# A recurrent decoder layer with 32 experts on one core: moves beside the last expert products and a final norm by tiles

## The chip, the cores and the metric

One core of one Trainium2 chip runs the kernel. The metric is the device time of one execution in microseconds (us), given as the median of the runs. TensorE is PE in the profile (PEld its weight loads), VectorE DVE, ScalarE ACT, GpSimd POOL, SyncE SP. SP computes nothing here and issues transfers.

## The reference, cut to what matters

One layer works on 288 tokens of width 1024: 256 of a prompt and 32 new ones of 8 sequences (8 x 4, "the samples"). A mixer of recurrent heads comes first, then a norm, then the mixture of experts and a gated embedding, and a last norm. The reference has depth 1; what lies at the end is:

```python
x = _layernorm(DEEPNORM_ALPHA * x + mix, ln1_g[l], ln1_b[l])
ple = jax.nn.sigmoid(x @ w_ple_gate[l]) * (p[l] @ w_ple_proj[l])
ffn = _moe(x, w_router[l], b_router[l], w_gate[l], b_gate[l], w_up[l], b_up[l],
           w_down[l], b_down[l])
x = _layernorm(DEEPNORM_ALPHA * x + ffn + ple, ln2_g[l], ln2_b[l])
```

`_moe` sends each token to its 4 best experts of 32. An expert is three matrices of 1024 x 1024 in float32 (gate, up, down; 4 MB each): `((up + 1) * glu) @ w_down + b_down`, where `glu = gate * sigmoid(1.702 * gate)`, gate and up clamped. All weights are float32, and all 32 experts are computed.

## The kernel before, in words

Tokens lie in three tiles: 0 and 1 are the prompt's rows (128 x 1024 each, `xs`), 2 the samples', kept as `xq` of 128 x 256: four quarters of the 1024 columns, 32 rows each, one below another.

The experts are worked off in 16 pairs, p = 0 to 15. Each expert of a pair has 64 slots for tokens, so a pair fills 128 rows. For each pair there are three stages, gate(p), up(p), down(p). A stage is a call of `products` (L1227): 8 steps k over the contraction, two halves of 512 output columns, two experts, so 32 PE products (all at L1240), in the order k, half, expert. After each k it calls a function that puts other PE work between the products: `beside_gate`, `beside_up`, `beside_down` (L1158). What lies there:

- `combine_split` (L1216), in the next pair's gate stage: the shares of a pair go back to the tokens, in five units (`UNITS`, two column halves for each prompt tile, one unit for the samples). DVE adds them to `xs` and `xq` and counts that in the semaphore `cb_added`, five for each pair.
- `ple_product(n, u)` (L1107), the embedding: for n = 0 to 7 one k step of `x @ w_ple_gate` beside down(5) to down(12); n = 8, which the code calls KT, is `p @ w_ple_proj` (L1129), in five units u. It lies beside up(14) (`PLE_LAST = 14`). Behind it come ACT's sigmoid, DVE's `ple_take` (a pass for each unit) and `add_embeds` (three passes), which makes x whole and counts that in `x_whole`.
- `x_to_bank(n)` (L1204): a product with an identity that puts a unit of x into a PSUM bank (`X_BANKS`), so that the shares of the last two pairs can be added up in that bank.

The last six stages are gate(14), up(14), gate(15), up(15), down(14), down(15). Units 2 and 3 of `x_to_bank` (tile 1) come at the end of up(15), 0 and 1 in down(14), 4 in down(15), where `combine_split` for pair 14 runs as well. After down(15), `combine_unit` (L1225) adds the last pair's shares: five units, in the order 0, 2, 1, 3, 4 (`LAST_UNITS`); ACT copies the first half of pair 15's y, DVE the second.

Weights come in parts. A part is half of a stage (k = 0 to 3, or 4 to 7), two loads of 2 MB, one for each expert (`unit_load`, L451), into 6 places of SBUF that hold three parts (tiles `ring` and `four`). SP issues all of them in one order that is written out by hand: a part's load is issued when PE has counted that it is done with the part that lay in these places before. The last two stages, down(14) and down(15), are loaded in transfers of 1 MB, two k steps of one expert each (`two_steps`, L454), and PE waits for them at k = 0, 2, 4 and 6. In down(15) `halves_last` changes the order at the end: first half of k = 6, first half of k = 7, then the second halves of both.

POOL issues the few loads that aren't weights of experts: `b_down` (L662, 128 KB, about 286 us in), then the embedding's weights in loads of 512 KB (`ple_w`, L671, two buffers), and at the end the last norm's gain and bias, `ln2_g` and `ln2_b` (L675, L676, 512 KB each, broadcast over 128 rows, into the buffers of `ple_w`), once the last weights have landed.

The last norm: DVE takes statistics of each unit as PE ends it (L2385), spreads those of the samples' quarters over a small PE product, and then treats tile 0, tile 1 and the samples one after another with `norm_stats` and `norm_apply`: (x - mean) * gain (L1798), reciprocal of the root that ACT took (L1800), times that, plus bias (L1807). Gain and bias of the samples (`ln_q`) are copied by ACT from `ln2_g` and `ln2_b` in eight pieces (`copy_quarters`). SP stores a tile when it is done (L552), the samples' in four stores of 32 KB (L555).

A loop for extra blocks (`extra > 0`, for experts with more than 64 tokens) stands behind; with these inputs it isn't taken.

Of the kernel before, what the change touches and what calls it, by code (L numbers as in the profile page):

```python
# [36 lines left out]
PLE_PAIR0, PLE_LAST = 5, 14  # L37
# [7 lines left out]
LAST_UNITS, X_BANKS = (0, 2, 1, 3, 4), (0, 1, 6, 7, 4)  # L45
# [72 lines left out]
def trunk_step(nc, a, o):  # L118
# [16 lines left out]
    with ExitStack() as ctx:  # L135
# [283 lines left out]
        def _(sp):  # L419
# [129 lines left out]
            for i, (_, r) in enumerate(TILES):  # L549
                sp.wait_ge(S["x_norm"], 7 + i)  # L550
                if i < 2:
                    sp.dma_start(y_dst[i], xs[:, i, :]).then_inc(S["y_out"], 16)  # L552
                else:
                    for q, y in enumerate(quarters(y_dst[2])):
                        sp.dma_start(y, xq[q * NS:(q + 1) * NS, :]).then_inc(S["y_out"], 16)  # L555
            sp.wait_ge(S["y_out"], 16 * 6)
# [3 lines left out]
        def _(pool):  # L560
# [120 lines left out]
        def _(pe):  # L681
# [428 lines left out]
            def ple_product(n, u):  # L1110
# [4 lines left out]
                if u == 0:  # L1115
# [3 lines left out]
                    pe.wait_ge(S["cb_added"], 5 * (PLE_PAIR0 + n if n < KT else PLE_LAST))  # L1119
# [42 lines left out]
            def beside_down(p, k):  # L1162
# [5 lines left out]
                if PLE_PAIR0 <= p < PLE_PAIR0 + KT and 1 <= k <= 5:  # L1168
# [59 lines left out]
            def products(p, bank0, lhs, w, sel_p, after_k, done, halves_last=False):  # L1228
# [21 lines left out]
                for k in range(KT):  # L1250
# [16 lines left out]
                    for half in range(2):  # L1267
                        if halves_last and k == KT - 2 and half == 1:
                            continue
                        if halves_last and k == KT - 1 and half == 1:  # L1270
                            one_half(k - 1, 1)
# [1186 lines left out]
```

## Time and profile before

| | |
|---|---|
| runs, us | 1199.97, 1199.58, 1199.9; median 1199.9 |
| profiled execution, span | 1199.7 us |
| PE busy | 1128.7 us, 94% |
| DVE, ACT, POOL busy | 33%, 17%, 5% |
| moved | 442.20 MB, mean 369 GB/s |
| chain that ended last | PE 62%, DMA 26%, DVE 7% |
| mean granted TensorE clock | 0.987 |

The profile is of one execution, and its span is 0.2 us below the median of the runs. "Busy" counts an engine's instructions, not what it waits for. The chain that ended last is followed backwards from the last instruction: at each step to what released it, or to the instruction before it on its engine; a piece "issue" is time in which the engine waited for nothing that the profile shows. "SPq" is the issue of a transfer, whose own time to landing is a piece "DMA". PEclk is the granted clock as a share of full speed, 1.00 being 2.4 GHz.

### The profile page before, as it was taken

Reading aid. Unit: us, or ns where it says so; the run is one execution under the profiler, and the core shown is the slowest. Engines: PE = TensorE matmul, PEld = TensorE weight load, DVE = VectorE, ACT = ScalarE, POOL = GpSimd, SP = SyncE. Lnnn points to the kernel's source line nnn. Section 1 sums busy time; section 2 is a strip of 40 time slices with the busy share of each in tenths; the row PEclk is TensorE's granted clock in tenths of the full one; section 3 lists DMA queues with packets and bytes.
Section 4 is the critical chain, followed back from the end, with each engine's and each line's share of the span. In section 5 each row is a group of like instructions: output and inputs, shape, how many; then the busy total and the mean of one; then the engine's idle time right before and its main releaser. Section 6 shows DMA issues by size and latency. Waiting matters only on the chain.

```text
span 1199.7 us, 13344 instructions
## 1 busy us (share of the span) xinstructions
PE 1128.7 (94%) x5741; PEld 476.1 (40%) x5756; DVE 401.0 (33%) x626; ACT 208.3 (17%) x390; POOL 57.2 (5%) x69
## 2 busy tenths in 40 slices
PE   6899999999999999999999999999999999999996
PEld 5677775644333332333333333333333333232331
DVE  6976445642222123222222222222222322212213
ACT  4345332511010110010101010101010101020011
POOL 2200241200000000000000000000000000000000
PEclk9999999999999999999999999999999999999998
DMA  9652227699999999999999999999999999999994
GB/s 318 209 178 70 71 75 249 273 361 414 428 429 428 428 429 428 428 428 429 413 430 428 429 426 430 427 429 426 428 423 430 421 430 426 428 428 428 411 423 155
DMA packets 44636, 442.20 MB, mean 369 GB/s; under 512 B 5104, under 2 KB 5536, under 8 KB 18464
## 3 DMA queue, kind: packets, MB, share of 16 engines
q1 hardware_dynamic: 39712, 425.67, 85.0%
q0 software_dynamic: 4864, 15.64, 4.1%
q8 instruction: 48, 0.79, 0.3%
q14 instruction: 12, 0.10, 0.0%
HBM read 436.56 MB, written 4.73 MB: 368 GB/s over the span
## 4 chain that ended last, share of the span: by engine, by line
PE 62%; DMA 26%; DVE 7%; issue 1%; ACT 1%; SPq 1%; POOL 1%; DVEq 0%
PE ps L1240 39%; DMA four<-in_w_up 20%; PE ps L734 6%; DMA four<-in_w_gate 5%; PE ps L1125 3%; PE ps L1007 2%; DVE y_s L2271 2%; PE ps L1180 1%; PE ps L1216 1%; PE ps L762 1%; PE ps L1283 1%; DVE h_s L2267 1%; DMA V<-in_p_sample 1%; PE ps L1129 1%; PE ps L1234 1%
## 5 line engine op out<-in xcount | busy, mean ns | idle before, releaser
L1240 PE MATMUL ps<-ring,hTe 128*64 128x512 f32 x688 | 207.0, 599 | 5.1 <-issue 5.1
L1240 PE MATMUL ps<-four,xTe 128*64 128x512 f32 x608 | 181.4, 611 | 10.2 <-DMA four<-in_w_up 10.2
L1240 PE MATMUL ps<-ring,xTe 128*64 128x512 f32 x400 | 128.9, 598 | 1.4 <-DMA four<-in_w_gate 1.4
L734 PE MATMUL ps<-xT,ring 128*128 128x288 f32 x448 | 117.7, 420 | 5.0 <-ACT rows L1447 2.4
L1240 PE MATMUL ps<-four,xTe1b 128*64 128x512 f32 x352 | 112.5, 600 | 8.7 <-DMA four<-in_w_up 8.7
L1240 PEld LDWEIGHTS ps<-ring,hTe 128*64 128x64 f32 x688 | 59.1, 136 | 122.5 <-issue 122.0
L1240 PE MATMUL ps<-four,hTe 128*64 128x512 f32 x256 | 106.6, 599 | 0.0
L734 PEld LDWEIGHTS ps<-xT,ring 128*128 128x128 f32 x448 | 86.1, 196 | 31.2 <-issue 3.0
L2267 DVE TENSOR_SCALAR h_s<-ps 128x512 f32<-128x512 f32 x32 | 21.8, 683 | 193.5 <-PE ps L1240 193.5
L1240 PEld LDWEIGHTS ps<-four,xTe 128*64 128x64 f32 x608 | 51.2, 139 | 79.6 <-issue 79.4
L2239 DVE TENSOR_TENSOR xs<-xs,ps 128x512 f32<-128x512 f32 x56 | 38.5, 687 | 117.6 <-PE ps L1216 117.6
L1240 PE MATMUL ps<-four,xTe1a 128*64 128x512 f32 x272 | 68.8, 624 | 5.3 <-DMA four<-in_w_gate 5.3
L1240 PE MATMUL ps<-ring,xTe1b 128*64 128x512 f32 x160 | 68.1, 601 | 2.9 <-DMA four<-in_w_up 1.9
L2244 DVE SCALAR_TENSOR_TENSOR y_s<-ps,slot_gate,z 128x1024 f32<-128x1024 f32 x15 | 19.3, 1284 | 132.1 <-ACT z L1447 132.1
L1240 PEld LDWEIGHTS ps<-ring,xTe 128*64 128x64 f32 x400 | 35.7, 136 | 65.2 <-issue 65.2
L1447 ACT ACTIVATE h_s<-g_s 128x1024 f32<-128x1024 f32 x16 | 16.9, 1056 | 250.9 <-DVE g_s L2257 250.9
L1240 PE MATMUL ps<-ring,xTe1a 128*64 128x512 f32 x240 | 57.6, 597 | 0.0
L1216 PE MATMUL ps<-z,OT 128*32 128x256 bf16 (+1 forms) x345 | 53.5, 327 | 2.4 <-issue 2.4
L1180 PE MATMUL ps<-OH,xb 128*128 128x256 bf16 (+1 forms) x432 | 53.0, 267 | 1.3 <-DVE OH L2208 1.3
L1180 PEld LDWEIGHTS ps<-OH,xb 128*128 128x128 bf16 x432 | 37.5, 101 | 29.7 <-issue 25.9
L2285 DVE TENSOR_TENSOR ple<-ple,ps 128x512 f32<-128x512 f32 x32 | 22.0, 687 | 78.1 <-PE ps L1125 66.6
L1240 PEld LDWEIGHTS ps<-four,xTe1b 128*64 128x64 f32 x352 | 31.1, 136 | 39.4 <-issue 39.4
(446 smaller groups left out, 1087.5 us busy)
## 6 DMA issues: line engine op xcount, KB each, us to landing
four<-in_w_gate SPq DMA_DIRECT2D x44, 2048.0 KB, 17.6
ring<-in_w_down SPq DMA_DIRECT2D x41, 2048.0 KB, 15.8
four<-in_w_up SPq DMA_DIRECT2D x33, 2048.0 KB, 15.9
ring<-in_w_up SPq DMA_DIRECT2D x31, 2048.0 KB, 15.1
ring<-in_w_gate SPq DMA_DIRECT2D x18, 2048.0 KB, 12.6
four<-in_w_down SPq DMA_DIRECT2D x13, 2048.0 KB, 18.0
ring<-in_w_in SPq DMA_DIRECT2D x28, 512.0 KB, 5.7
ring<-in_w_down SPq DMA_DIRECT2D x10, 1024.0 KB, 16.3
```

What stands on the lines that cost most here:

```text
L734: last = mm(ps[:, bank, 0:NT], w, xT[:, k, :], start=k == 0, stop=k == KT - 1)
L1007: last = mm(out, (HA if k < H else HB)[:, k % H, t0:t0 + r], w[:, c], start=k == 0, stop=k == KT - 1)
L1125: last = mm(out, xT2[n % 2][:, t0:t0 + r], ple_w[n % 2][:, c], start=True, stop=True)
L1180: mm(out, xb[:, i, q, cols_k], OH[:, i, c0:c0 + w], start=i == 0 and q == 0, stop=False)
L1216: last = mm(out, ot[:, t0:t0 + r], z[q][:, c], start=q == 0 and bank is None, stop=q == 2 and bank is None)
L1240: last = mm(ps[64 * q:64 * q + 64, bank0 + half, :], lhs(k, q), weights(stage, k, q)[:, half * 512:(half + 1) * 512], start=w == 2 and k = ...
L1447: return nc.scalar.activation(out, in_, func, **kw)
L2239: tt(x, x, ps[:, CB_BANKS[n], 0:512 if i < 2 else QW], ALU.add).then_inc(S["cb_added"], 1)
L2244: stt(y_s[:, :], ps[:, 4:6, :].rearrange("p b n -> p (b n)"), slot_gate[:, p % 3:p % 3 + 1], z[0][:, :], ALU.mult, ALU.subtract).then_inc( ...
L2267: ts(h_s[:, c], ps[:, 2 + half, :], LIMIT, -LIMIT, ALU.min, ALU.max).then_inc(S["u_ok"], 1)
L2271: stt(by_row(y_s[:, :])[:, 64 * half:64 * half + 64, :], h_s[:, c].rearrange("r (p k) -> r p k", k=KT), 1.0, g_s[:, c].rearrange("r (p k) ...
L2285: last = tt(sum_, sum_, new, ALU.mult if n == KT else ALU.add)
```

## The change

Four things change.

1. Embedding's product KT goes from beside up(14) to beside down(13) (k = 1 to 5), with the sigmoids, `ple_take` and `add_embeds` that hang on it.
2. `x_to_bank(2)` and `(3)` go from the end of up(15) to k = 5 of up(14), behind waits for `x_whole` and for the adds of pair 13.
3. The weights of down(15) for k = 6 and 7 come in four loads of one k step (512 KB) and no longer in two of two steps; PE waits for k = 6 and k = 7 apart. `halves_last` goes, and the last combine units run in the order 0 to 4.
4. The last norm: DVE takes tile 0's mean and first pass between the statistics of units 1 and 2. Tile 1's second pass is cut in two halves, stored apart. One reciprocal serves all three tiles. The samples' tile goes over ACT (Identity with scale and shift, from PSUM), POOL (times gain, plus bias), and ACT issues its four stores. The gain and bias in the samples' form come from eight loads of 32 KB that POOL issues right behind `b_down`; ACT's eight copies go.

```diff
-PLE_PAIR0, PLE_LAST = 5, 14
+PLE_PAIR0 = 5
...
-LAST_UNITS, X_BANKS = (0, 2, 1, 3, 4), (0, 1, 6, 7, 4)
+X_BANKS = (0, 1, 6, 7, 4)
...
@@ SP @@
                     for half in range(2):
+                        if (late, part, half) == (LATE_STAGES - 1, 1, 1):
+                            continue
                         for q in range(2):
...
+            for k in (6, 7):
+                for q in range(2):
+                    src = w_two[2][2 * LAST + q, 3]
+                    sp.dma_start(place_at(fill_of(len(STAGES) - 1, 1, q))[:, k - 4, :], src[:, (k - 6) * D:(k - 5) * D]
+                                 ).then_inc(slot_full[LATE_HALVES[-1][1][q]] if k == 6 else two_full[q], 16)
...
-            for i, (_, r) in enumerate(TILES):
-                sp.wait_ge(S["x_norm"], 7 + i)
-                if i < 2:
-                    sp.dma_start(y_dst[i], xs[:, i, :]).then_inc(S["y_out"], 16)
-                else:
-                    for q, y in enumerate(quarters(y_dst[2])):
-                        sp.dma_start(y, xq[q * NS:(q + 1) * NS, :]).then_inc(S["y_out"], 16)
-            sp.wait_ge(S["y_out"], 16 * 6)
+            for n, (i, c) in enumerate(((0, slice(0, D)), (1, slice(0, 512)), (1, slice(512, D)))):
+                sp.wait_ge(S["x_norm"], 7 + n)
+                sp.dma_start(y_dst[i][:, c], xs[:, i, c]).then_inc(S["y_out"], 16)
+            sp.wait_ge(S["y_out"], 16 * 7)
@@ POOL @@
+            pool.wait_ge(S["x_norm"], 6)
+            for n, v in enumerate(("ln2_g", "ln2_b")):
+                for q in range(4):
+                    pool.dma_start(ln_q[q * NS:(q + 1) * NS, n, :],
+                                   a[v][0][q * QW:(q + 1) * QW].partition_broadcast(NS)).then_inc(S["ln3_in"], 16)
...
-                pool.wait_ge(slot_full[LATE_HALVES[-1][1][q]], 64)
+                pool.wait_ge(two_full[q], 48)
...
-            pool.wait_ge(S["ln3_in"], 32)
+            pool.wait_ge(S["ln3_in"], 160)
+            pool.wait_ge(S["ln_std"], 10)
+            nc.gpsimd.tensor_tensor(xq[:, :], xq[:, :], ln_q[:, 0, :], ALU.mult).then_inc(S["rest_ok"], 1)
+            pool.wait_ge(S["rest_ok"], 3)
+            nc.gpsimd.tensor_tensor(xq[:, :], xq[:, :], ln_q[:, 1, :], ALU.add).then_inc(S["xq_done"], 1)
@@ PE @@
-                if PLE_PAIR0 <= p < PLE_PAIR0 + KT and 1 <= k <= 5:
+                if PLE_PAIR0 <= p <= PLE_PAIR0 + KT and 1 <= k <= 5:
...
+                    elif stage == len(STAGES) - 1 and k == 7:
+                        for q in range(2):
+                            pe.wait_ge(two_full[q], 48)
...
-                if p == PLE_LAST and 1 <= k <= 5:
-                    ple_product(KT, k - 1)
-                if p == LAST and k == KT - 1:
+                if p == LAST - 1 and k == 5:
                     pe.wait_ge(S["x_whole"], 3)
+                    pe.wait_ge(S["cb_added"], 5 * (LAST - 1))
                     x_to_bank(2)
                     x_to_bank(3)
...
-                     beside_last_down, S["y_mm"], True)
+                     beside_last_down, S["y_mm"])
...
-            for n in LAST_UNITS:
+            for n in range(5):
@@ ACT @@
-                    if p == PLE_LAST:
+                    if p == PLE_PAIR0 + KT:
...
-            act.wait_ge(S["ln3_in"], 32)
-            copy_quarters(ln2_g, ln2_b)
...
+            act.wait_ge(S["ln_var"], 10)
+            f(xq[:, :], summed(2), ACT.Identity, scale=mv[:, 2, 3:4], bias=mv[:, 2, 2:3]).then_inc(S["ln_std"], 1)
+            act.wait_ge(S["xq_done"], 1)
+            for q, y in enumerate(quarters(y_dst[2])):
+                act.dma_start(y, xq[q * NS:(q + 1) * NS, :]).then_inc(S["y_out"], 16)
@@ DVE @@
-            for m, n in enumerate(LAST_UNITS):
-                dve.wait_ge(S["cb_mm"], 5 * LAST + m + 1)
+            def first_mean():
+                return nc.vector.bn_aggr(mv[:, 0, 0:2], lns[:, 0, :, :].rearrange("p q s -> p (q s)"))
+            def centred(i):
+                return stt(xs[:, i, :], summed(i), mv[:, i, 0:1], ln2_g[:, :], ALU.subtract, ALU.mult)
+            for n in range(5):
+                dve.wait_ge(S["cb_mm"], 5 * LAST + n + 1)
                 step(nc.vector.bn_stats(lns[:, n // 2, n % 2, :], x_unit(n)))
+                if n == 1:
+                    dve.wait_ge(S["ln3_in"], 160)
+                    step(first_mean())
+                    step(centred(0))
...
-            dve.wait_ge(S["ln3_in"], 32)
-            for i in range(3):
-                norm_stats(i, 7 + i)
-            for i in range(3):
-                norm_apply(i, 7 + i)
+            dve.sem_inc(S["ln_var"], 1)
+            norm_stats(1, 8)
+            dve.wait_ge(S["ln_var"], 8)
+            step(centred(1))
+            norm_stats(2, 9)
+            dve.wait_ge(S["ln_std"], 9)
+            step(nc.vector.reciprocal(mv[:, :, 3:4], mv[:, :, 2:3]))
+            stt(xs[:, 0, :], xs[:, 0, :], mv[:, 0, 3:4], ln2_b[:, :], ALU.mult, ALU.add).then_inc(S["x_norm"], 1)
+            stt(mv[:, 2, 2:3], mv[:, 2, 0:1], -1.0, mv[:, 2, 3:4], ALU.mult, ALU.mult).then_inc(S["ln_var"], 1)
+            for half in range(2):
+                c = slice(half * 512, (half + 1) * 512)
+                stt(xs[:, 1, c], xs[:, 1, c], mv[:, 1, 3:4], ln2_b[:, c], ALU.mult, ALU.add).then_inc(S["x_norm"], 1)
```

How the instructions stand. On PE before, at the start of up(14) (L1234 is the bias, L1240 the products of experts, `ring` and `four` the places of weights, L1129 the embedding's product from `pT` and the two buffers of `ple_w`):

```order
L1234 MATMUL ps<-bias_125,sel_127 128x512 x2
L1240 MATMUL ps<-ring,xTe1a 64x512 x8
L1129 MATMUL ps<-ple_w_171,pT 128x512
L1129 MATMUL ps<-ple_w_172,pT 128x512
L1240 MATMUL ps<-ring,xTe1a 64x512 x4
L1129 MATMUL ps<-ple_w_171,pT 128x512
L1129 MATMUL ps<-ple_w_172,pT 128x512
L1240 MATMUL ps<-ring,xTe1a 64x512 x4
```

Now, inside down(13) (line numbers of the changed kernel: L1256 are the products of experts, L1145 the embedding's; `hTe` is the input of a down stage):

```order
L1256 MATMUL ps<-ring,hTe 64x512
L1256 MATMUL ps<-four_138,hTe 64x512
L1145 MATMUL ps<-ple_w_171,pT 128x512
L1145 MATMUL ps<-ple_w_172,pT 128x512
L1256 MATMUL ps<-ring,hTe 64x512
L1256 MATMUL ps<-four_138,hTe 64x512
L1256 MATMUL ps<-ring,hTe 64x512
L1256 MATMUL ps<-four_138,hTe 64x512
L1145 MATMUL ps<-ple_w_171,pT 128x512
L1145 MATMUL ps<-ple_w_172,pT 128x512
```

The five units have gone from between products that read `xTe1a`, up(14)'s input, to between products that read `hTe`, two stages earlier on PE.

On PE before, where up(15) ends and down(14) begins (L1204 is `x_to_bank`, `cf` holds the identity; L1283 are transposes):

```order
L1240 MATMUL ps<-ring,xTe1b 64x512
L1240 MATMUL ps<-four_138,xTe1b 64x512
L1204 MATMUL ps<-xs,cf 128x512 x2
L1240 MATMUL ps<-ring,hTe 64x512 x8
L1283 MATMUL ps<-cf,y_s 128x128 x8
L1240 MATMUL ps<-ring,hTe 64x512 x8
```

Now, in up(14), behind k = 5 (L1220 is `x_to_bank`):

```order
L1256 MATMUL ps<-four_139,xTe1b 64x512
L1256 MATMUL ps<-four_137,xTe1b 64x512
L1256 MATMUL ps<-four_139,xTe1b 64x512
L1220 MATMUL ps<-xs,cf 128x512 x2
L1256 MATMUL ps<-four_137,xTe1b 64x512
L1256 MATMUL ps<-four_139,xTe1b 64x512
```

The two units of tile 1 no longer stand in front of down(14), but two stages earlier.

On DVE, behind its copy of the second half of y, before:

```order
L2382 COPY y_s<-ps 128x512
L2385 BN_STATS lns<-ps 128x6 x5
L1769 TENSOR_TENSOR lnq<-lns,cf 128x24
L2387 COMPARE_AND_BRANCH
L2389 COPY xs<-ps 128x512 x4
```

Now (`mv` holds means and variances, `ple_w_171` the norm's gain; L1786 spreads the samples' statistics):

```order
L2393 COPY y_s<-ps 128x512
L2403 BN_STATS lns<-ps 128x6 x2
L2396 BN_AGGR mv<-lns 128x2
L2399 SCALAR_TENSOR_TENSOR xs<-ps,mv,ple_w_171 128x1024
L2403 BN_STATS lns<-ps 128x6 x3
L1786 TENSOR_TENSOR lnq<-lns,cf 128x24
L2409 COMPARE_AND_BRANCH
```

Tile 0's mean and its first pass stand between the statistics of units 1 and 2; before, all five statistics came first.

## Rows read from the trace of the kernel before

**Rows 1.** Page, GB/s moved in each of 40 equal slices of the span.

```profile
GB/s 318 209 178 70 71 75 249 273 361 414 428 429 428 428 429 428 428 428 429 413 430 428 429 426 430 427 429 426 428 423 430 421 430 426 428 428 428 411 423 155
```

**Rows 2.** Chain of waits, late part: start us, us, what it waited for or ran.

```profile
1049.22 20.62 DMA four<-in_w_gate
...
1122.81 15.79 DMA four<-in_w_up
...
1138.73 7.09 PE ps L1240 x32
```

**Rows 3.** Timeline of SP's issues, 1066:1070; then DMA issues, window 1147.20:1147.24 (KB, us to landing).

```profile
1067.38 0.81 SPq L451 DMA_DIRECT2D ring<-in_w_up  x2
...
four<-in_w_down SPq DMA_DIRECT2D x1, 1024.0 KB, 21.1
```

**Rows 4.** Chain of waits, the tail up to the last weights.

```profile
1145.82 1.92 PE ps L1204 x4
...
1157.84 10.45 PE ps L1240 x48
...
1168.29 0.13 issue
...
1170.35 0.16 issue
...
1178.97 1.01 PE ps L1240 x4
```

**Rows 5.** DMA issues, window 1157.34:1157.38.

```profile
ring<-in_w_down SPq DMA_DIRECT2D x1, 1024.0 KB, 20.8
```

**Rows 6.** Chain of waits, embedding's last product in up(14), first and last piece.

```profile
1093.97 1.91 PE ps L1129 x4
...
1109.10 1.00 PE ps L1129 x16
```

**Rows 7.** Timeline of PE behind down(13); then windows: us, busy by engine, PEclk, DMA share, GB/s.

```profile
1069.99 2.69 PE L1240 MATMUL ps<-four,xTe1a 128*64 128x512 f32 x6 [2.11 <-DMA four<-in_w_gate]
...
1070.00:1074.00 4.00, 4.00 (x12) 1.54 (x14) 1.23 (x1) 3.10 (x4) 0.00 (x0) 0.57 1.02 434
1136.00:1140.00 4.00, 2.10 (x10) 0.57 (x8) 0.00 (x0) 0.00 (x0) 0.00 (x0) 1.00 1.01 426
```

**Rows 8.** DMA issues, windows 276.86:276.90, 286:287 and 288.52:288.56.

```profile
four<-in_w_gate SPq DMA_DIRECT2D x1, 2048.0 KB, 11.8
...
ple_w<-in_w_ple_gate POOLq DMA_DIRECT2D x1, 512.0 KB, 12.2
ple_w<-in_b_down POOLq DMA_DIRECT2D x1, 128.0 KB, 6.8
...
four<-in_w_gate SPq DMA_DIRECT2D x1, 2048.0 KB, 12.1
```

**Rows 9.** The end: chain; DVE's groups by form; SP's timeline; DMA issued at 1197.7.

```profile
1183.78 3.65 PE ps L1225 x8
1188.25 0.44 DVE lns L2385
1195.90 0.48 DVE xq L1807
...
L1807 DVE SCALAR_TENSOR_TENSOR xs<-xs,mv,ple_w 128x1024 f32<-128x1024 f32 x2 | 2.6, 1285 | 0.1
...
1196.41 1.73 SPq L555 DMA_DIRECT2D out<-xq  x4
...
out<-xq SPq DMA_DIRECT2D x1, 32.0 KB, 1.6
```

**Rows 10.** Groups by form on POOL (whole span) and ACT (11:12.2): busy us, mean ns.

```profile
L622 POOL TENSOR_SCALAR OA<-OA,gains 128x288 f32<-128x288 f32 x4 | 4.0, 1003 | 16.4 <-ACT OA L1447 16.4
L648 POOL TENSOR_TENSOR rests<-rests,xb 128x1024 f32<-128x1024 f32 x1 | 2.1, 2127 | 1.2 <-ACT xb L1447 1.2
...
L1447 ACT ACTIVATE xq<-xq,shift,mv 128x256 f32<-128x256 f32 x1 | 0.6, 588 | 0.0
```

More of the change, by code:

```diff
@@ L398, in columns, with summed @@
             return [(ps[NS * q:NS * q + NS, bank, 0:256], slice(q * 256, (q + 1) * 256)) for q in (2 * half, 2 * half + 1)]
+        def summed(i):
+            b = X_BANKS[2 * i]
+            return ps[:, b:b + 2, :].rearrange("p b n -> p (b n)") if i < 2 else ps[:, b, 0:QW]
         def out_bank(i, half):
@@ L1118, in ple_product @@
                         pe.wait_ge(S[f"ple_w_in{m % 2}"], 16 * (m // 2 + 1))
-                    pe.wait_ge(S["cb_added"], 5 * (PLE_PAIR0 + n if n < KT else PLE_LAST))
+                    pe.wait_ge(S["cb_added"], 5 * (PLE_PAIR0 + n))
                 if u >= 2:
@@ L1226, in combine_unit, with products @@
                 last.then_inc(S["cb_mm"], 1)
-            def products(p, bank0, lhs, w, sel_p, after_k, done, halves_last=False):
+            def products(p, bank0, lhs, w, sel_p, after_k, done):
                 for half in range(2 if w < 2 else 0):
@@ L1267, in products @@
                     for half in range(2):
[L1268 to L1271, printed above, removed]
                         one_half(k, half)
@@ L1321, in beside_gate @@
                         if p > PLE_PAIR0:
-                            pe.wait_ge(S["ple_added"], 5 * (min(p - PLE_PAIR0, KT) + (p > PLE_LAST)))
+                            pe.wait_ge(S["ple_added"], 5 * min(p - PLE_PAIR0, KT + 1))
                         if p == 1:
@@ L1784, in row_unit @@
                 return xs[:, n // 2, n % 2 * 512:n % 2 * 512 + 512] if n < 4 else xq[:, :]
-            def summed(i):
-                b = X_BANKS[2 * i]
-                return ps[:, b:b + 2, :].rearrange("p b n -> p (b n)") if i < 2 else ps[:, b, 0:QW]
             def norm_apply(i, n):
@@ L1796, in norm_apply @@
                 else:
-                    g, b = (ln_g[:, :], ln_b[:, :]) if n < 7 else (ln2_g[:, :], ln2_b[:, :])
-                step(stt(x, x if n < 7 else summed(i), mv[:, i, 0:1], g, ALU.subtract, ALU.mult))
+                    g, b = ln_g[:, :], ln_b[:, :]
+                step(stt(x, x, mv[:, i, 0:1], g, ALU.subtract, ALU.mult))
                 dve.wait_ge(S["ln_std"], n)
@@ L2360, in _ @@
                     selector(LAST, sel[LAST % 2])
-                if p == PLE_LAST:
-                    ple_take(KT)
                 up_half(p)
-                if p == PLE_LAST:
-                    add_embeds()
                 if p + 1 < GATHERS:
@@ L2377, in _ @@
                     add_biases()
-                if PLE_PAIR0 <= p < PLE_PAIR0 + KT:
+                if PLE_PAIR0 <= p <= PLE_PAIR0 + KT:
                     ple_take(p - PLE_PAIR0)
+                if p == PLE_PAIR0 + KT:
+                    add_embeds()
             split_rest(LAST - 1)
@@ L2423, in _ @@
                 dve.wait_ge(S["x_back"], 5)
-            dve.wait_ge(S["ln3_in"], 32)
-            for i in range(3):
-                norm_stats(i, 7 + i)
-            for i in range(3):
-                norm_apply(i, 7 + i)
+                first_mean().then_inc(S["x_back"], 1)
+                dve.wait_ge(S["x_back"], 6)
+                centred(0).then_inc(S["x_back"], 1)
+                dve.wait_ge(S["x_back"], 7)
+            dve.sem_inc(S["ln_var"], 1)
[10 more added lines that the diff above has]
+                stt(xs[:, 1, c], xs[:, 1, c], mv[:, 1, 3:4], ln2_b[:, c], ALU.mult, ALU.add).then_inc(S["x_norm"], 1)
 _INS = ["x_prompt", "x_sample", "state_mlstm_C", "state_mlstm_n", "state_mlstm_m", "state_hgrn_S", "p_prompt",
```

## The prediction

> **What bounds the kernel now.** I began with the page's 40 slices: GB/s stands at 411 to 430 from slice 10 to slice 39 [rows 1], which is the weight stream. Then the chain of waits: it ends in the norm and its stores; followed back, PE sets the end from 1138.73 on, and ahead of that stand landings of weights [rows 2]. Two of them, 1049.22 + 20.62 = 1069.85 and 1122.81 + 15.79 = 1138.60, have 14 loads of 2 MB between them (gate(14)'s second part, then three stages of four): 68.75 / 14 = 4.91 us each. The loads follow one another without a hole, whoever waits.
>
> Third, when the loads are issued. The next landing after 1069.85 is two loads on, 1079.6, so a load issued at 1067.38 has some 12 us of work ahead of it; one issued at 1147.22 lands 21.1 later, at 1168.3 [rows 3], more than four times 4.91. The queue is never dry, so an earlier release changes no landing. What can change the end is (a) what else the queues carry, (b) when PE meets the last landings, and (c) the work behind the last landing.
>
> In the tail [rows 4] PE runs 48 products from 1157.84, waits 0.13 at 1168.29 (for the half of down(15)'s first part with k = 2 and 3, landed at 1168.3), waits 0.16 at 1170.35 for DVE's z, and waits for nothing at 1178.97, where k = 6 begins: these last weights, issued at 1157.36, landed 20.8 later, 1178.1 to 1178.2 [rows 5]. PE and the landing at 1168.3 are level, with PE early by a hair.
>
> **The sum, against the profiled execution's 1199.7** (0.2 below the median of the runs, 1199.9).
>
> *Embedding's last product.* Four products of 1.91 and one of 1.00 [rows 6], 8.64 on PE, leave up(14) and enter down(13). PE stood idle for 2.11 behind down(13), until gate(14)'s weights came, and ran at a mean granted clock of 0.57 in the four us after that [rows 7]. With 8.64 more in down(13) that pause and that slow stretch go, and the release that let a load be issued at 1067.38 comes at about 1076. The backlog then reaches to 1079.6: 3.7 are left, the landings stay put. up(14) is 8.64 - 1.92 shorter, so PE is in step again by its end. DVE's passes and ACT's three sigmoids move along, on engines that are busy 33% and 17% of the span. Taken: 0. Bounds: no gain, since no landing moves; a loss of up to 1, if the queue does run low.
>
> *x of tile 1.* Two of these passes, 1.92 [rows 4], leave the end of up(15). PE then reaches k = 0 of down(15) at 1157.84 + 32 products of 0.218 (10.45 / 48) - 1.92 = 1162.9, and the landing for k = 0 is two loads of 1 MB before 1168.3, at 1163.4 (by 4.91 for 2 MB): it waits 0.5. It reaches k = 2 at 1163.4 + 16 x 0.218 = 1166.9 and waits 1.4. From 1168.3 all is as before, only DVE's z has had its time: 0.16 is won. Bounds: 0 and the whole 1.92 (rival A).
>
> *Single steps and the halves' order.* PE took k = 6 up 0.8 after its weights had landed, so weights for k = 6 that land earlier win nothing; k = 7 is taken up over 2 later than k = 6, after a load that ends where it ended. y's first half is now done four products (0.87) before the end and not eight; ACT has that long to copy it, and its Identity over 128x256 takes 0.59 [rows 10]. DVE's copy of the second half is wanted by the second combine unit, no longer by the third. 0; bounds 0 and a loss of 0.4.
>
> *Eight loads of 32 KB* for the sample rows' ln2 enter POOL's queue behind b_down, about 287, with the stream already full: landings at 276.88 + 11.8 = 288.7 and 288.54 + 12.1 = 300.6 [rows 8], two 2 MB loads in 11.9 and not in 9.8. In these 2.1 went b_down, 128 KB, and a 512 KB load; at 4.91 per 2 MB their bytes are 1.5, and 0.6 is beside bytes. Eight times 32 KB is 0.6 by bytes; with half of that 0.6, 0.9. As the stream stays full to the end, 0.9 arrives at 1168.3 and behind it. Bounds: 0.5 (most of the bytes), and 7.2, eight times what b_down seems to cost (2.1 less 1.2 for 512 KB). I take 0.9, near the lower end, because the row's own 640 KB cost little more than their bytes. The eight ACT copies that go ran beside PE's combine and win nothing.
>
> *Norm by tiles.* s is the start of the five combine units, 1183.78. Before: last statistics end at s + 4.9, the sample's last DVE pass at s + 12.6, the last of four stores is issued at 1196.41 + three quarters of 1.73 = 1197.7 and lands 1.6 later, s + 15.5 [rows 9]. Now DVE takes tile 0's mean and centring (a pass over 128x1024 takes 1.28) after unit 1, in the place of 0.2 of waits for PE: statistics end at s + 6.2. Then spread and means 0.4, tile 1's centring 1.3, the sample's mean, ACT's root and one reciprocal 0.8, tile 0's second pass 1.3, the sample's shift 0.2: s + 10.2. The sample goes on elsewhere: Identity on ACT 0.6; two POOL passes over 128x256, bounded by POOL's 128x1024 at 2.12 / 4 = 0.53 and its 128x288 at 1.0 [rows 10], taken 0.75 each; four stores issued by ACT, 0.2 for hand-overs, 1.3 to the last issue, 1.6 to its landing: s + 15.4. DVE's own last pass ends near s + 11.7, with time for its stores. -0.1, bounds -0.5 and +0.5. The Trainium skill, "GPSIMD Engine Reference", Elementwise — side-by-side cycle accounting, has GpSimd at about half of the vector engine's speed on a tensor_tensor add. By that rule a pass here takes twice DVE's 0.48, 0.96 (an estimate), and the sum would be 0.4 higher.
>
> Sum: 1199.7 + 0 - 0.16 + 0 + 0.9 - 0.1 = 1200.3, against the median 1200.5. (A measurement of this kernel can't tell less than 0.2%, 2.4 us, from no change.)
>
> **Rivals.**
>
> *A, x's 1.92 counts in full.* If PE and not the landing at 1168.3 sets the end, 1.76 more is won: 1198.7. For it: the chain stays on PE from 1138.73 to 1168.29, 30 us without a wait. Against it: the 0.13 at 1168.29, on a landing that a full queue sets. 0.12.
>
> *B, each small load costs the stream a fixed time (slower).* At b_down's 0.9 each, eight cost 7.2 and not 0.9: 1206.8. The place is the stream at 287 to 300; it decides against me from about 2.7 there on. For it: not all of the 2.1 is bytes. Against it: two transfers in those rows show 0.6 beyond bytes together, and a queue of loads was running beside them. The Trainium skill, "DMA: Bandwidth & Descriptors", Bandwidth, says that transfers under 64 KB are dominated by their descriptors; its table has 0.68 us for 4 KB and 0.95 us for 64 KB, so that eight would be some 6.5 us one after another (an estimate). No row here has many small loads in a full stream. 0.10.
>
> *C, the new wait of 1.4 before k = 2 lowers the clock.* After the idle 2.11 before 1069.99 the granted clock was 0.57 over four us; in the four us that hold an idle 1.90 before 1138.73 it was 1.00 [rows 7]. If it falls as at 1070, 43% of four us are lost: 1.7, so 1202.2. Against it: this wait is shorter than both. 0.08.
>
> *D, one more hole:* the queue runs low behind down(13), or POOL takes over 1.0 a pass: about 1 more, 1201.5. 0.08.
>
> **How the numbers follow.** My forecast, 1200.5, has 0.62. The range takes in A with the low ends of loads and norm (1198.7 - 0.4 - 0.3 = 1198.0) and C with the norm's upper end (1202.2 + 0.4 = 1202.6). Outside it are B and little else. Faster by over 0.2% (under 1197.5) needs more than A with every low end: 0.04. Slower (over 1202.3): B's 0.10 and 0.03 from C and D: 0.13. Within: 0.83.
>
> **What would show it.** Right: PE goes from down(13) into gate(14) with no pause and no lowered clock; all landings from 300 us on come 0.5 to 1.3 later than before; PE waits about 0.5 at down(15)'s k = 0 and 1.4 at k = 2, and nowhere at k = 6 and 7; the sample's stores are issued by ACT last, after POOL passes of 0.5 to 1.0. Wrong: the landing at 300.6 moves by over 2; or the landing at 1168.3 comes earlier than before; or PE meets k = 2 with no wait; or the DVE chain, not the sample's, ends last.

## The result: slower by 0.32%, where 0.05% was forecast

The changed kernel takes 1203.03 us (median of 18 runs, 1199.82 to 1205.15); the kernel before 1199.07 (18 runs, 1197.61 to 1202.02). The ratio is 1.0032, 95% interval 1.0025 to 1.0039: 3.8 us slower, between 3.0 and 4.7. The forecast was 1200.5 with a range to 1202.6.

The profiled executions hide this: their spans are 1199.7 and 1200.1, under 0.5 apart. In the runs of the changed kernel a run's time is 1.8 to 1.9 above its span (1201.96 and 1200.1 in the profiled one), so the profiled execution of before was one of about 1201.5, some 2.5 above its median, and the changed kernel's was one of the quicker. What differs by chance is when the experts' stream begins: the landing of the load issued at 276.88 [rows 8] came at 288.6, in the changed kernel at 275.41 + 10.5 = 285.9 (x_moves and x_moves_b below are one kernel, and have 288.0 and 283.6). Behind that point the two traces can be compared stretch by stretch.

The DMA issues of the changed kernel: in the window 275.40 to 275.42 and 285 to 289, and seven loads of 2 MB later, 312.59 to 312.61.

```profile
four<-in_w_gate SPq DMA_DIRECT2D x1, 2048.0 KB, 10.5
...
ple_w<-in_b_down POOLq DMA_DIRECT2D x1, 128.0 KB, 7.3
ln_q<-in_ln_g POOLq DMA_DIRECT2D x4, 32.0 KB, 5.8
ln_q<-in_ln_b POOLq DMA_DIRECT2D x4, 32.0 KB, 9.1
...
ring<-in_w_down SPq DMA_DIRECT2D x1, 2048.0 KB, 12.2
```

Between the first and the last landing lie 312.60 + 12.2 - 285.9 = 38.9 us for seven loads. In the kernel before the same load landed 10.9 behind its issue at 314.06, 325.0 - 288.6 = 36.4. So the eight small loads took 2.5 us from the stream, not 0.9. From now on "the seven landings" are this stretch. The DMA issues of the kernel before at 314.06 and 269.32, then of the changed kernel at 267.85:

```profile
ring<-in_w_down SPq DMA_DIRECT2D x1, 2048.0 KB, 10.9
four<-in_w_gate SPq DMA_DIRECT2D x1, 2048.0 KB, 14.5
...
four<-in_w_gate SPq DMA_DIRECT2D x1, 2048.0 KB, 12.3
```

The stretch doesn't depend on when the stream begins, but it does on where POOL's loads fall: `b_down` is issued 1.1 to 3.0 us ahead of its first landing, and in some traces that landing is late already. In the changed kernel it came 285.9 - 280.1 = 5.8 behind the landing before it, in the kernel before 288.6 - 283.8 = 4.8. Counted from that earlier landing, "the eight landings", the change takes 44.7 against 41.2: 3.5 more. In the kernels without extra loads the seven take 36.3 to 37.0 and the eight 41.2 to 42.0, so a difference of under 0.8 between two traces says nothing. Behind this stretch the stream lost nothing more: from its end to the landing for k = 2 of down(15) the stream took 843.1, before 843.3.

The chain of waits of the changed kernel, from up(14) to the last combine units (L1220 is `x_to_bank`, L1241 `combine_unit`):

```profile
1104.98 1.91 PE ps L1220 x4
...
1119.61 18.36 DMA four<-in_w_up
1137.96 0.14 issue
1138.10 7.11 PE ps L1256 x32
...
1146.60 21.29 DMA four<-in_w_down
1167.88 0.14 issue
1168.02 1.94 PE ps L1256 x8
...
1178.57 1.87 PE ps L1256 x8
...
1183.38 1.96 PE ps L1241 x4
```

The landing for k = 2 of down(15) (1146.60 + 21.29) is now the last wait of the chain for weights, and PE's last stretch starts with it: before, PE reached it level [rows 4]. From 1168.02 to the combine units it is 15.36; before, from 1168.41 (1168.29 + 0.13) to 1183.78, 15.37. The timeline of PE there, with what ended an idle stretch in brackets:

```profile
1163.03 0.61 PE L1256 MATMUL ps<-ring,hTe_last 128*64 128x512 f32 x1 [0.86 <-DMA four<-in_w_down]
...
1168.02 0.61 PE L1256 MATMUL ps<-ring,hTe_last 128*64 128x512 f32 x1 [1.34 <-DMA four<-in_w_down]
```

These are the two waits that were forecast at 0.5 and 1.4 for the 1.92 of tile 1's x: nothing is won.

The window behind down(13) (us, busy by engine, PEclk, DMA share, GB/s):

```profile
1068.00:1072.00 4.00, 4.00 (x29) 1.18 (x29) 0.85 (x2) 0.00 (x0) 0.00 (x0) 1.00 0.99 422
1072.00:1076.00 4.00, 4.00 (x20) 1.15 (x18) 2.96 (x4) 0.57 (x1) 0.00 (x0) 1.00 0.93 397
1076.00:1080.00 4.00, 4.00 (x20) 1.32 (x20) 2.30 (x2) 1.60 (x2) 0.00 (x0) 1.00 0.94 365
```

PE is busy throughout, at full clock: the pause of 2.11 and the slow stretch of [rows 7] are gone, as forecast, and the end has nothing of it. But the queue ran low here, as the prediction had it among its bounds: 397 and 365 GB/s in 1072 to 1080, where the kernel before moved 414 and 438, and the load issued at 1075.43, with one load left ahead of it, landed 5.6 behind that one, 0.7 over the stream's 4.9. By the 843.1 above nothing of that is left at down(15) in this execution.

The timeline of the end of the changed kernel:

```profile
1192.41 1.28 DVE L2457 SCALAR_TENSOR_TENSOR xs<-xs,mv,ple_w 128x1024 f32<-128x1024 f32 x1
1193.61 0.15 DVE L2458 SCALAR_TENSOR_TENSOR mv<-mv 128x1 f32<-128x1 f32 x1
1193.68 1.41 DVE L2461 SCALAR_TENSOR_TENSOR xs<-xs,mv,ple_w 128x512 f32<-128x512 f32 x2
1193.72 2.49 SPq L562 DMA_DIRECT2D out<-xs  x3
1193.80 0.56 ACT L1461 ACTIVATE xq<-ps,mv 128x256 f32<-128x256 f32 x1 [1.64 <-DVE mv L2458]
1194.51 1.16 POOL L691 TENSOR_TENSOR xq<-xq,ln_q 128x256 f32<-128x256 f32 x1 [14.98 <-ACT xq L1461]
1195.75 0.72 POOL L693 TENSOR_TENSOR xq<-xq,ln_q 128x256 f32<-128x256 f32 x1
1196.50 1.85 ACTq L1766 DMA_DIRECT2D out<-xq  x4
...
out<-xq ACTq DMA_DIRECT2D x1, 32.0 KB, 1.6
```

The last store is issued at 1197.9 (the last row is that issue) and lands 1.6 later, 1199.5: 16.2 behind the start of the combine units (1183.31 by PE's first instruction of them), where before it was 15.6 ([rows 9], from the first such instruction there, 1183.71). POOL's passes took 1.16 and 0.72, not 0.75 each.

### The profile page after: what moved, and what is told of

Same layout as the page of the kernel before. It is cut to its first block, busy times and chain, and to the rows that moved or that the text cites. A ratio compares the mean times of both kernels' runs of the same rounds, so it can differ in the third digit from the quotient of the medians.

```text
span 1200.1 us, 13361 instructions
## 1 busy us (share of the span) xinstructions
PE 1127.9 (94%) x5756; PEld 474.0 (39%) x5756; DVE 401.3 (33%) x624; ACT 205.5 (17%) x383; POOL 63.1 (5%) x79
## 4 chain that ended last, share of the span: by engine, by line
PE 62%; DMA 27%; DVE 7%; issue 1%; ACT 1%; SPq 1%; POOL 1%; POOLq 0%; DVEq 0%
PE ps L1256 38%; DMA four<-in_w_up 19%; PE ps L750 6%; DMA four<-in_w_gate 5%; PE ps L1141 3%; PE ps L1023 2%; DVE y_s L2284 2%; PE ps L1232 2%; DMA four<-in_w_down 2%; PE ps L1196 1%; PE ps L778 1%; DVE h_s L2280 1%; PE ps L1298 1%; DMA V<-in_p_sample 1%; PE ps L1250 1%
## 5 line engine op out<-in xcount | busy, mean ns | idle before, releaser
L1256 PE MATMUL ps<-ring,hTe 128*64 128x512 f32 x688 | 208.2, 600 | 6.2 <-issue 5.1
L1256 PE MATMUL ps<-four,xTe 128*64 128x512 f32 x608 | 181.3, 611 | 10.9 <-DMA four<-in_w_up 9.1
L1256 PE MATMUL ps<-ring,xTe 128*64 128x512 f32 x400 | 129.0, 598 | 0.0
L1256 PE MATMUL ps<-four,xTe1b 128*64 128x512 f32 x352 | 113.9, 610 | 7.7 <-DMA four<-in_w_up 7.7
L1256 PEld LDWEIGHTS ps<-ring,hTe 128*64 128x64 f32 x688 | 58.5, 136 | 124.7 <-issue 124.2
L1256 PE MATMUL ps<-four,hTe 128*64 128x512 f32 x256 | 107.0, 599 | 0.0
L1256 PEld LDWEIGHTS ps<-four,xTe 128*64 128x64 f32 x608 | 51.3, 139 | 80.5 <-issue 80.3
L2252 DVE TENSOR_TENSOR xs<-xs,ps 128x512 f32<-128x512 f32 x56 | 38.5, 688 | 114.6 <-PE ps L1232 114.6
L1256 PE MATMUL ps<-ring,xTe1b 128*64 128x512 f32 x160 | 68.1, 601 | 4.8 <-DMA four<-in_w_up 2.7
L1256 PE MATMUL ps<-four,xTe1a 128*64 128x512 f32 x272 | 65.5, 598 | 4.2 <-DMA four<-in_w_gate 2.5
L1256 PEld LDWEIGHTS ps<-ring,xTe 128*64 128x64 f32 x400 | 35.7, 136 | 63.9 <-issue 63.9
L1256 PE MATMUL ps<-ring,xTe1a 128*64 128x512 f32 x240 | 57.1, 596 | 0.0
L1232 PE MATMUL ps<-z,OT 128*128 128x512 bf16 (+1 forms) x360 | 56.9, 329 | 0.0
L1196 PEld LDWEIGHTS ps<-OH,xb 128*128 128x128 bf16 x432 | 37.3, 100 | 29.5 <-issue 25.7
L1256 PEld LDWEIGHTS ps<-four,xTe1b 128*64 128x64 f32 x352 | 31.6, 139 | 39.7 <-issue 39.7
## 6 DMA issues: line engine op xcount, KB each, us to landing
ring<-in_w_up SPq DMA_DIRECT2D x31, 2048.0 KB, 15.5
ring<-in_w_gate SPq DMA_DIRECT2D x18, 2048.0 KB, 12.2
```

What stands on the lines that cost most here:

```text
L1196: mm(out, xb[:, i, q, cols_k], OH[:, i, c0:c0 + w], start=i == 0 and q == 0, stop=False)
L1232: last = mm(out, ot[:, t0:t0 + r], z[q][:, c], start=q == 0 and bank is None, stop=q == 2 and bank is None)
L1256: last = mm(ps[64 * q:64 * q + 64, bank0 + half, :], lhs(k, q), weights(stage, k, q)[:, half * 512:(half + 1) * 512], start=w == 2 and k = ...
L2252: tt(x, x, ps[:, CB_BANKS[n], 0:512 if i < 2 else QW], ALU.add).then_inc(S["cb_added"], 1)
```

## Experiments

A run's time scatters by about 1.5 us, so the verdicts rest on three stretches of each trace (one execution of each kernel): the seven landings, PE's way to the combine units, and "the tail", from PE's first combine unit to the last store's landing. The time stands beside them, as the ratio to the kernel before with its 95% interval.

### Which part of the change costs

**x_loads** (the kernel before, with the eight small loads and without ACT's copies):

```diff
+            pool.wait_ge(S["x_norm"], 6)
+            for n, v in enumerate(("ln2_g", "ln2_b")):
+                for q in range(4):
+                    pool.dma_start(ln_q[q * NS:(q + 1) * NS, n, :],
+                                   a[v][0][q * QW:(q + 1) * QW].partition_broadcast(NS)).then_inc(S["ln3_in"], 16)
...
-            copy_quarters(ln2_g, ln2_b)
```

> The kernel before with nothing but the eight small loads in place of ACT's eight copies. Theory 1: the five landings at 285 to 310 take 24.2 and not 21.7, and the median is 2.5 us above the kernel before. Theory 2: about 0.9 above, the five landings in 22.6.

Ratio 1.0020 (1.0008 to 1.0033). The seven landings take 38.6, against 36.4 without: 2.2, and the eight say the same. The tail is 15.6 as before. The small loads alone account for over half of the change's loss.

**x_copies** (the changed kernel with the reverse of that edit):

> The changed kernel without the eight small loads; ACT's eight copies stand again behind its copy of y, so the moves and the new norm are left. Theory 1 (the small loads hold the stream by 2.5 us at 285 to 305, the new norm costs 0.8, the moves nothing): the five landings from the first load behind 284 on take 21.7 and not 24.2, and the median is 0.8 us above the kernel before, 2.5 to 3 below the changed one. Theory 2 (the small loads cost 0.9 as I forecast, and the moves cost some 2 by a later PE): the median is about 3 us above the kernel before.

Ratio 1.0005 (0.9992 to 1.0019). The seven landings 37.0, and the tail 16.7: with the loads gone, what is left is the tail, 1.1. POOL's passes are the same as in the changed kernel, the last store landed 2.1 behind its issue instead of 1.6; so the tail costs 0.6 to 1.1.

**x_moves and x_moves_b** (the kernel before with the three moves alone; the same kernel twice):

> The kernel before with the three moves alone (embedding's last product to down(13), tile 1's x to up(14), last weights by single steps with the plain order of halves and units); old norm, old copies. Theory 1: within 0.4 us of the kernel before, and in the trace the landing for k = 2 of down(15) sets PE, with a wait of over 1 us in all before it. Theory 2: some 2 us above.

> x_moves once more, because its first interval held both theories. Theory 1 (the moves do nothing to the landings): together the two are within 0.6 us of the kernel before, and the trace has again 833 us from the fifth landing at 310 to the landing at 1143, and 40.1 from there to the last combine units. Theory 2 (the moves cost): 1.5 us or more above, and one of these stretches longer.

Ratios 1.0013 (0.9999 to 1.0028) and 0.9999 (0.9988 to 1.0010). The first is a scatter of runs: in its trace the seven landings take 36.35, PE waits for weights at k = 0 and k = 2 as in the changed kernel, and the tail is 15.6. The timeline of PE in x_moves:

```profile
1162.69 0.61 PE L1247 MATMUL ps<-ring,hTe_last 128*64 128x512 f32 x1 [0.65 <-DMA four<-in_w_down]
...
1167.66 0.61 PE L1247 MATMUL ps<-ring,hTe_last 128*64 128x512 f32 x1 [1.32 <-DMA four<-in_w_down]
...
1169.76 0.59 PE L1223 MATMUL ps<-z,OT 128*128 128x512 bf16 x2 [0.16 <-issue]
```

The moves neither win nor lose anything that these runs can tell; even the 0.16 before the first share, which I had counted as won, stands there still. It isn't a wait for a late z.

**x_late** (the changed kernel with the eight small loads issued behind ln2's two, at 1179):

```diff
             pool.dma_start(ln2_b[:, :], a["ln2_b"][0].partition_broadcast(P)).then_inc(S["ln3_in"], 16)
+            for n, v in enumerate(("ln2_g", "ln2_b")):
+                for q in range(4):
+                    pool.dma_start(ln_q[q * NS:(q + 1) * NS, n, :],
+                                   a[v][0][q * QW:(q + 1) * QW].partition_broadcast(NS)).then_inc(S["early_in"], 16)
```

> The changed kernel with its eight small loads issued behind the last weights and the two loads of ln2, at about 1179, where no stream runs; moves and new norm stay. Theory (the stream pays for small loads only because it is full): the eleven landings from 285 on take 55.9 as before, the end behind the start of the last combine units is as in the changed kernel or in x_copies, 16.1 to 16.8, and the median is 2 to 2.5 below the changed kernel, 0.5 to 1.2 above the kernel before. Rival (the eight cost as much at the end, on ACT's, SP's or POOL's queues): no lower than the changed kernel.

Ratio 1.0017 (1.0005 to 1.0029). The seven landings are back at 36.6, the tail is 16.2. The time came down from 3.8 above the kernel before to 2.0, 1.8 where the trace says 2.3; the intervals hold that.

### Why the small loads cost more than their bytes

The seven landings take 36.3 to 36.6 in most kernels without extra loads (36.8 in x_split, 37.0 in x_copies). 256 KB more are 0.6 by bytes. The kernels below load 256 KB (x_narrow 512 KB, x_split nothing) at the place of the change's loads, between `b_down` and the first 512 KB of `ple_w`. All but x_sixteen are the kernel before with that alone added, and nothing reads what is loaded.

> The changed kernel with the same rows of the samples' ln2 in sixteen loads of 16 KB instead of eight of 32 KB: bytes and rows are the same, only the number of transfers is doubled. If the 2.5 us that the eight cost the stream at 285 to 310 belong to the transfer (0.3 each), the four 2 MB landings behind the first take about 26.5 and the median rises by 2.4 over the changed kernel; if they belong to the rows and their bytes, they take 24.2 as before and the median stays within 0.8.

38.4 (ratio 1.0027, 1.0016 to 1.0038): no dearer than eight. A fixed price for each transfer, my rival B, is not it.

> The kernel before, plus two loads of 128 KB (32 rows of 4 KB each, the same 256 KB as the eight small loads) from POOL at the same place, into a buffer where nothing reads them; ACT's copies stay. If the 2.0 to 2.5 us that the eight cost the stream belong to their 256 rows of 1 KB, these 64 rows of 4 KB cost little over their bytes, 0.6 to 0.9, and the eleven landings from 285 on take 56.5 to 56.8 (55.9 without, 58.2 to 58.5 with the eight). If any 256 KB from POOL's queue cost this, 58 or more. The end then moves by the same number.

38.5 (ratio 1.0011, 1.0002 to 1.0021). A quarter of the rows cost the same: rows of 1 KB aren't the price either.

> x_rows showed that two loads into 32 partitions each hold the stream as long as eight or sixteen do, so neither the number of transfers nor the rows of 1 KB set the price. Here the kernel before has two extra loads of 128 KB (256 KB again, nothing reads them) that go to all 128 partitions, 1 KB in each. If the price comes from writing to 32 partitions at a time, these cost their bytes, 0.6 to 0.9: the eleven landings from 285 on take 56.5 to 56.9. If 256 KB from POOL's queue cost over 2 whatever they write to, they take 58 or more.

> The kernel before with four extra loads of 128 KB into 32 partitions each (32 rows of 4 KB, a different 32 partitions each time, 512 KB in all, nothing reads them). If a load into 32 partitions costs about 1.0 to 1.2 each, the eleven landings take 59.9 to 60.8, 4 to 4.9 more than the 55.9 without, and the median rises by about as much; by bytes alone 57.2.

x_wide 38.4 (ratio 1.0010, 0.9998 to 1.0022), x_narrow 39.4 (1.0032, 1.0019 to 1.0045): twice the bytes cost 0.9 more than in x_rows, not 2 (by the eight landings nothing more, 44.2 in both). So either the number of partitions is not the price, or something else made x_wide dear. What was left: the 512 KB load behind now waits for these loads, and one row of memory is read 32 or 128 times.

```diff
+            for n in range(2):
+                pool.dma_start(ple_w[0][:, n * QW:(n + 1) * QW], w_pg[KT - 1][:, n * QW:(n + 1) * QW]).then_inc(S["ln3_in"], 16)
+            pool.wait_ge(S["ln3_in"], 32)
```

This is x_plain; x_half writes `ple_w[0][64 * n:64 * n + 64, 0:512]`, x_slim reads `b_down` into `ple_w[0][n * NS:(n + 1) * NS, :]`; x_split adds only a wait for `b_down`.

> The kernel before with one wait more: POOL issues the first 512 KB of the embedding's weights only once b_down has landed, as the extra loads of x_rows, x_wide and x_narrow made it do; no load is added. If the split of POOL's loads into two groups costs the 1.3 us that these three cost beyond their bytes, the seven landings take 37.5 or more; if not, 36.3 to 36.6.

> x_wide with its two loads of 128 KB taken from 128 different rows each instead of one row read 128 times; nothing reads them. If the repeated row is the price, the seven landings take 37.0 to 37.4; if not, 38.3 or more as in x_wide.

> The kernel before plus eight loads of 32 KB at the same place and of the same shape as the change's (32 partitions, 1 KB each), but each of their 32 rows comes from another place of memory (rows of an embedding weight), where the change reads one row of 1 KB 32 times; ACT's copies write over them. If reading one row many times is the price, the eight cost their bytes, 0.6 to 0.9, and the seven landings behind the first at 285 take 37.0 to 37.4 (36.4 without, 38.4 to 38.9 with the change's eight). If any second group of loads behind b_down costs 2, they take 38.3 or more.

> x_plain with both loads of 128 KB into 32 partitions each (b_down's 32 rows of 4 KB, read twice, so no row is read many times). If writing into 32 partitions at a time is what makes 256 KB dear, the seven landings take 38.2 to 38.8, as with the eight loads; if it is not, 37.1 to 37.5 as in x_plain.

> Between x_plain and x_slim: two loads of 128 KB into 64 partitions each, 2 KB in each, from different rows. If the price falls with the number of partitions, the seven landings take 37.4 to 38.0, between the two.

| kernel | partitions of a load | rows read | seven landings, us | above x_split | eight landings, us | above x_split | ratio, 95% interval |
|---|---|---|---|---|---|---|---|
| x_split | no load | | 36.8 | | 41.6 | | 1.0001, 0.9988 to 1.0015 |
| x_plain | 128 | all different | 37.3 | 0.5 | 42.1 | 0.5 | 1.0014, 1.0004 to 1.0025 |
| x_half | 64 | all different | 38.0 | 1.2 | 43.5 | 1.8 | 1.0017, 1.0004 to 1.0031 |
| x_slim | 32 | 32, read twice | 38.6 | 1.8 | 43.4 | 1.8 | 1.0018, 1.0004 to 1.0033 |
| x_eight | 32 | all different | 38.5 | 1.7 | 43.3 | 1.7 | 1.0019, 1.0007 to 1.0030 |
| x_wide | 128 | one, 128 times | 38.4 | 1.6 | 43.3 | 1.7 | 1.0010, 0.9998 to 1.0022 |

The DMA issues that make two of these numbers, first and last of the stretch: x_plain at 277.05 and 314.22, then x_slim at 275.47 and 312.64.

```profile
four<-in_w_gate SPq DMA_DIRECT2D x1, 2048.0 KB, 12.0
ring<-in_w_down SPq DMA_DIRECT2D x1, 2048.0 KB, 12.1
```

```profile
four<-in_w_gate SPq DMA_DIRECT2D x1, 2048.0 KB, 12.0
ring<-in_w_down SPq DMA_DIRECT2D x1, 2048.0 KB, 13.3
```

314.2 + 12.1 - 289.1 is 37.2 and 312.6 + 13.3 - 287.5 is 38.4; the table has the unrounded landings. The issues of x_half at 268.01, 275.57 and 312.74, then that of x_slim at 267.91:

```profile
four<-in_w_gate SPq DMA_DIRECT2D x1, 2048.0 KB, 12.6
four<-in_w_gate SPq DMA_DIRECT2D x1, 2048.0 KB, 10.5
ring<-in_w_down SPq DMA_DIRECT2D x1, 2048.0 KB, 11.3
...
four<-in_w_gate SPq DMA_DIRECT2D x1, 2048.0 KB, 14.7
```

The same bytes cost 0.5 us as a load writes to 128 partitions and 1.7 to 1.8 as it writes to 32, by the seven landings and by the eight; in these three traces (x_plain, x_slim, x_eight) `b_down` is issued equally far, 2.8 to 2.9, ahead of the first landing. So in a full stream a narrow load holds up more than its bytes. That is the change's case, eight loads into 32 partitions each. For 64 partitions the seven landings say 1.2 and the eight 1.8: in x_half the first landing came 5.5 behind the one before it, in x_slim 4.9. The Trainium skill, "SBUF — State Buffer", Door 1: The DMA port swizzle, ties a transfer's rate to how many of 16 ports its partitions reach, and has 0..31 and 0..63 reach the same eight. The direction from 128 to 32 agrees; whether 64 costs as 32 does, these runs don't settle (1.2 or 1.8 against 1.8). A row that is read many times seems to cost as well (x_wide against x_plain, 1.1), but the two don't add up in the change: x_eight, without it, is as dear as x_loads (38.5 and 38.6). One trace stands behind each of these numbers, kernels without loads differ by up to 0.8 (x_plain's 0.5 lies within that), and the times don't part these kernels: their intervals overlap. The price isn't in proportion to the bytes either: why x_narrow's 512 KB cost so little more than the 256 KB of x_rows stays open.

### The tail

**x_early** (x_copies with the samples' part brought forward), **x_dve** (x_copies with the samples' two passes on DVE, last), **x_first** (x_early with these two on DVE, ahead of tile 1's halves):

```diff
-            dve.wait_ge(S["ln_var"], 8)
+            norm_stats(2, 9)
+            dve.wait_ge(S["ln_var"], 9)
             step(centred(1))
-            norm_stats(2, 9)
             dve.wait_ge(S["ln_std"], 9)
             step(nc.vector.reciprocal(mv[:, :, 3:4], mv[:, :, 2:3]))
+            stt(mv[:, 2, 2:3], mv[:, 2, 0:1], -1.0, mv[:, 2, 3:4], ALU.mult, ALU.mult).then_inc(S["ln_var"], 1)
             stt(xs[:, 0, :], xs[:, 0, :], mv[:, 0, 3:4], ln2_b[:, :], ALU.mult, ALU.add).then_inc(S["x_norm"], 1)
-            stt(mv[:, 2, 2:3], mv[:, 2, 0:1], -1.0, mv[:, 2, 3:4], ALU.mult, ALU.mult).then_inc(S["ln_var"], 1)
```

> x_copies with another order on DVE at the end: both means first, then tile 1's centring, the reciprocal and the samples' shift, and only then tile 0's second pass, so that ACT and POOL have the samples' tile 1.3 us earlier, and their work and the stores lie beside DVE's last passes. If the samples' chain sets the end (theory 1), the end comes 1.3 to 1.9 earlier behind the start of the last combine units than in x_copies, and the median is 0.5 to 1.1 below the kernel before. If the stores of the prompt's tiles set it, the gain is under 0.6.

> x_copies with the samples' two passes on DVE behind tile 1's halves instead of on POOL. Theory 1 (POOL's two passes of 1.16 and 0.72 and what they do to DVE and to SP's issues are what the new norm loses): the two passes take 0.3 to 0.5 each on DVE, DVE's halves 0.65 and not 0.75, SP's last issue 0.4 and not 1.26, and the last landing comes 15.3 to 15.7 behind the start of the last combine units instead of 16.7. Rival (ACT's four issues and its Identity lose it): 16.3 or more.

> x_early with the samples' two passes on DVE, between tile 0's second pass and tile 1's halves. If POOL's work slowed DVE there (its halves took 1.21 in x_early, 0.75 in x_copies), the halves take 0.65 to 0.75 and the last landing comes 14.6 to 15.1 behind the start of the last combine units (15.5 in x_early and in the kernel before): 0.4 to 0.9 us won over the kernel before, too little for the timing to show. If the halves slowed down for another reason, it stays at 15.5 or more.

Tails: x_copies 16.7, x_early 15.5, x_dve 15.65, x_first 15.6, the kernel before 15.6. Ratios 1.0001 (0.9989 to 1.0014), 1.0017 (1.0005 to 1.0030), 1.0013 (1.0004 to 1.0021); the last two lie higher than their tails say. In x_dve's trace, and in x_early's, the stream took longer between the seven landings and down(15)'s landing for k = 2 (844.4 and 845.3; 842.9 to 843.6 in all other kernels), in x_first's it didn't, so that stays open. The samples' chain on POOL was what the new norm lost, as x_early and x_dve show in two ways (x_early won 1.2 on x_copies, a little under what was expected). But x_first missed its 14.6 to 15.1: its last store was issued at 1196.5 and took 2.8 to land behind the 256 KB stores. No order that I tried ends clearly before the old one. The groups of DVE and POOL by form (busy us, mean ns), first of x_early, then of x_first:

```profile
L2458 DVE SCALAR_TENSOR_TENSOR xs<-xs,mv,ple_w 128x512 f32<-128x512 f32 x2 | 2.3, 1209 | 0.0
...
L688 POOL TENSOR_TENSOR xq<-xq,ln_q 128x256 f32<-128x256 f32 x1 | 1.1, 1051 | 0.1
L686 POOL TENSOR_TENSOR xq<-xq,ln_q 128x256 f32<-128x256 f32 x1 | 1.0, 1029 | 13.5 <-ACT xq L1456 13.5
```

```profile
L2458 DVE SCALAR_TENSOR_TENSOR xs<-xs,mv,ple_w 128x512 f32<-128x512 f32 x2 | 1.4, 746 | 0.0
...
L2455 DVE TENSOR_TENSOR xq<-xq,ln_q 128x256 f32<-128x256 f32 x1 | 0.4, 425 | 0.0
```

The same DVE pass takes 1.21 us beside a POOL pass and 0.75 without one; POOL's take 1.03 and 1.05 beside DVE, 0.72 alone. The Trainium skill, "SBUF — State Buffer", SBUF: two separate sides, has a pair of ports that DVE (with two inputs in SBUF) and GpSimd lock against each other for a whole instruction; these rows agree.

## Why the prediction was wrong, point by point

- **Eight small loads: 0.9 taken, 2.5 measured** (3.5 by the eight landings; 2.2 in x_loads). This is the step that failed. I priced them near their bytes because 640 KB had cost 2.1 against 1.5. But 512 of these 640 KB go to 128 partitions; put down at their bytes, 1.2, they leave 0.9 for the 128 KB of `b_down`, whose 32 rows go to 32 partitions. The bound of 7.2 had the right row and the wrong unit: sixteen loads cost no more than eight (x_sixteen), and what raised the price was the few partitions (x_plain 0.5, x_slim 1.8). Twice `b_down`, 256 KB, would have been 1.8 by that row, and that is what x_slim measured over x_split.
- **Norm by tiles: -0.1 taken, +0.6 measured** (1.1 in x_copies), above the +0.3 that my range allowed for (0.4 over the -0.1). DVE had the shift 10.45 behind the combine's start, 10.2 was forecast; POOL's pair took 1.88 instead of 1.5; ACT's last issue began 1.4 behind its first, not 1.3. The 1.0 a pass of rival D would have been nearer than my 0.75: 0.94 is the mean of the two.
- **x of tile 1: 0.16 taken, 0 measured.** The waits came as forecast (0.86 and 1.34 in the changed kernel, 0.65 and 1.32 in x_moves); the 0.16 remained. Rival A is out.
- **Embedding's last product, single steps, order of halves: 0 and 0.** The pause and the slow clock behind down(13) went and the end had nothing of it; no wait at k = 6 or 7. That "the landings stay put" was not so: the queue ran low in 1072 to 1080 and a landing there was 0.7 late. In this execution none of it was left at the end (843.1 against 843.3); whether the 1 to 2 us that x_early and x_dve lost in that stretch come of the moves isn't shown.
- **The clock (rival C):** the wait of 1.34 was followed by no lowered clock.
- **The base.** I took the profiled 1199.7 for 0.2 below a median run. The span leaves out about 1.9 of a run's time, so that execution was about 2.5 above the median; the forecast, made as a difference to the median, isn't moved by this, but a comparison of the two spans would have been wrong by it.

Together, by the traces: 2.5 and 0.6, and 0.3 between the last landing and the last instruction, 3.4 in all; with the eight landings' 3.5 it is 4.4. The measured 3.8 (3.0 to 4.7) lies between. The 0.3 (0.66 against 0.40 before) is no scatter: the stretch is 0.64 in x_late and 1.34 in x_sixteen, which also have both the small loads and the new norm, and 0.40 in all other kernels. Why isn't shown.

## What to carry to other kernels

In a saturated stream price a small load by the nearest row of the same shape, partitions above all: 256 KB cost here 1.8 us into 32 partitions and 0.5 into 128. Put such loads where the stream is not full, or keep the copy on an idle engine: the eight ACT copies were free. A pass handed to GpSimd beside VectorE passes over SBUF slows both; before handing work over, see whether the chain it leaves is the one that ends last.

## What the runs showed of the hardware beyond that

The moves buy slack that a median hardly shows. In x_slim, which has the old order, the granted clock fell to 1.2 GHz (0.50 in 1141 to 1142) after a pause of 2.33 before 1139.66, and 32 products took 8.78 instead of 7.09 [rows 2]; PE, level with its weights, carried that to the end (x_slim's combine units come 21.7 behind the landing for k = 0 of down(15), 20.4 in all others but x_eight). In x_moves_b the clock fell in the same place, behind a pause of 2.70, and it cost nothing, since PE still had 0.53 to wait. The pause alone doesn't decide it: in the changed kernel one of 2.71 before 1138.10 was followed by 1.00. The chain of waits of x_slim, then the window of x_moves_b:

```profile
1139.66 8.78 PE ps L1244 x32
...
1160.47 12.17 PE ps L1244 x56
```

```profile
1134.00:1138.00 4.00, 3.95 (x12) 1.49 (x14) 0.00 (x0) 0.00 (x0) 0.00 (x0) 0.57 1.02 424
```

x_eight, also of the old order, lost the same 1.3 (combine units 21.7 behind that landing), x_early, with the moves, nothing (20.4) after its own slow stretch.
